# Full-precision products of the recurrent gates and of the sums of squares become products of split halves

**Profile.** How to read it: one execution, slowest core, us unless ns; L and a number is a source line. 1 busy time by engine, 2 the same in 40 slices (tenths; PEclk the granted TensorE clock), 3 DMA queues, 4 the chain that set the end, 5 groups by cost and what they waited for, 6 DMA issues and landing times.

```text
span 905.9 us, 14481 instructions
## 1 busy us (share of the span) xinstructions
PE 891.5 (98%) x5450; PEld 789.4 (87%) x5450; DVE 665.7 (73%) x1195; ACT 472.4 (52%) x802; POOL 34.0 (4%) x61
## 2 busy tenths in 40 slices
PE   8999999999999999999998999999999999999998
PEld 7899988999999888777886778889988899999886
DVE  6998764788886667765878877698853688888442
ACT  7667531576664424456646655475721566664220
POOL 0001000010000000000000000000000000100000
PEclk9999999999999999999998999999999999999999
DMA  7366533767664234221221021266623666675330
GB/s 253 120 158 173 127 113 104 197 176 186 171 195 134 87 116 152 104 73 67 93 94 47 1 94 47 93 162 167 172 87 98 185 177 185 186 180 153 108 127 35
DMA packets 21500, 117.69 MB, mean 130 GB/s; under 512 B 2640, under 2 KB 2768, under 8 KB 14160
## 3 DMA queue, kind: packets, MB, share of 16 engines
q1 hardware_dynamic: 16128, 88.32, 27.8%
q0 software_dynamic: 5328, 28.84, 16.0%
HBM read 86.74 MB, written 2.10 MB: 98 GB/s over the span
## 4 chain that ended last, share of the span: by engine, by line
PE 89%; DVE 4%; ACT 3%; DMA 2%; issue 2%; SPq 0%; DVEq 0%; ACTq 0%
PE bank L1421 29%; PE bank L1423 28%; PE bank L1422 28%; DMA w_lo<-raw 1%; PE bank L1641 1%; PE bank L1664 1%; PE bank L1603 1%; DVE ws_lo L931 1%; DMA x<-xT_dram 1%; ACT w_hi L537 1%; ACT w_lo L531 0%; PE bank L1654 0%; DVE t_lo L870 0%; PE bank L1577 0%; DVE sums L919 0%
## 5 line engine op out<-in xcount | busy, mean ns | idle before, releaser
L1421 PE MATMUL bank<-t_hi,w_hi 128*128 128x256 f32 (+1 forms) x848 | 253.7, 299 | 2.4 <-DMA w_lo<-raw 1.6
L1423 PE MATMUL bank<-t_hi,w_lo 128*128 128x256 f32 (+1 forms) x848 | 251.4, 297 | 0.0
L1422 PE MATMUL bank<-t_lo,w_hi 128*128 128x256 f32 (+1 forms) x848 | 251.2, 296 | 0.0
L1421 PEld LDWEIGHTS bank<-t_hi,w_hi 128*128 128x128 f32 x848 | 159.5, 188 | 9.3 <-DMA w_lo<-raw 1.7
L511 ACT ACTIVATE w_hi<-raw 128x1024 fp32r<-128x1024 f32 (+2 forms) x106 | 89.0, 888 | 149.9 <-PE bank L1423 149.9
L1422 PEld LDWEIGHTS bank<-t_lo,w_hi 128*128 128x128 f32 x848 | 159.2, 188 | 6.0 <-issue 0.5
L1423 PEld LDWEIGHTS bank<-t_hi,w_lo 128*128 128x128 f32 x848 | 159.4, 188 | 5.2
L1421 PE MATMUL bank<-act_hi,w_hi 128*128 128x512 f32 x352 | 137.1, 390 | 0.0
L1423 PE MATMUL bank<-act_hi,w_lo 128*128 128x512 f32 x352 | 137.1, 389 | 0.0
L1422 PE MATMUL bank<-act_lo,w_hi 128*128 128x512 f32 x352 | 137.0, 389 | 0.0
L858 DVE TENSOR_TENSOR w_lo<-raw,w_hi 128x1024 fp32r<-128x1024 f32 (+2 forms) x106 | 103.5, 1018 | 10.9 <-ACT w_hi L511 10.4
(11 more groups left out here) (216 smaller groups left out, 1550.5 us busy)
## 6 DMA issues: line engine op xcount, KB each, us to landing
raw<-w_in_dram SPq DMA_DIRECT2D x43, 1024.0 KB, 4.8
w_lo<-raw POOLq DMA_DIRECT2D x36, 768.0 KB, 5.7
raw<-w_out1b_dram SPq DMA_DIRECT2D x8, 768.0 KB, 4.5
raw<-w_qkv_dram SPq DMA_DIRECT2D x6, 1024.0 KB, 4.8
raw<-w_out2b_dram SPq DMA_DIRECT2D x8, 768.0 KB, 4.4
raw<-w_out1a_dram SPq DMA_DIRECT2D x8, 640.0 KB, 3.8
raw<-w_out2a_dram SPq DMA_DIRECT2D x8, 640.0 KB, 3.8
raw<-w_rnn_dram SPq DMA_DIRECT2D x4, 1024.0 KB, 4.8
```

The source lines that it names most:

```text
L1421: pe.matmul(dst, s_hi, m_hi, start=first, stop=False, skip_group_check=added)
L1422: pe.matmul(dst, s_hi, m_lo, start=False, stop=False, skip_group_check=added)
L1423: return pe.matmul(dst, s_lo, m_hi, start=False, stop=last, skip_group_check=added)
```

**Timings so far.**

- median of 3 runs: 906.05 us
- profiled execution, its own time: 907.83 us
- its span in the trace: 905.9 us
- TensorE (PE) busy: 891.5 us, 98%
- weight loads (PEld) busy: 789.4 us, 87%
- VectorE (DVE) busy: 665.7 us, 73%
- ScalarE (ACT) busy: 472.4 us, 52%
- chain that ended last, PE: 89%
- chain that ended last, DVE and ACT: 4% and 3%

**Task.**

```python
def rms_norm(x, g):
    xf = x.astype(jnp.float32)
    y = xf * lax.rsqrt(jnp.mean(xf * xf, axis=-1, keepdims=True) + EPS)
    return (y * g.astype(jnp.float32)).astype(x.dtype)
...
    xb = xc.reshape(B, S, N_RNN_BLOCKS, RNN_BLOCK)
    r = jax.nn.sigmoid((jnp.einsum('bsnc,ncd->bsnd', xb, w_a).reshape(B, S, D_RNN) + b_a).astype(jnp.float32))
    i = jax.nn.sigmoid((jnp.einsum('bsnc,ncd->bsnd', xb, w_x).reshape(B, S, D_RNN) + b_x).astype(jnp.float32))
...
    x = x + 0.5 * swiglu_ffn(rms_norm(x, ffn1_norm[l]), ffn1_w_in[l], ffn1_w_out[l])
    h = rms_norm(x, mix_norm[l])
...
    x = x + 0.5 * swiglu_ffn(rms_norm(x, ffn2_norm[l]), ffn2_w_in[l], ffn2_w_out[l])
```

**Patch.** The ones, the summed squares, the block-diagonal weights and the channels are split. A gate is now three products of halves instead of one fp32 product. A sum of squares is two products (the ones have no low half). ScalarE gets the copies and VectorE the subtractions for it. The sums move in TensorE's order: the first from three quarters through the first tile of the second chunk to the middle of that chunk's second tile, the second from between the first two recurrent tiles to the middle of the second, and the third from the last quarter of the first chunk to its end. In the second feed-forward VectorE takes the reciprocal behind its first combination of blocks instead of ahead of it. The halves lie in memory that is free at that time: those of the squares over the factor and over the squares themselves, those of the gates in the later places of the queries and keys.

```diff
+        sq_sum_hi = nc.alloc_sbuf_tensor_at("sq_sum_hi", [P, SEQ], F32R, offset=RSTD_AT)
+        sq_sum_lo = nc.alloc_sbuf_tensor_at("sq_sum_lo", [P, SEQ], F32R, offset=SQ_SUM_AT)
...
+        bd_hi = region("bd_hi", [P, 2 * RT * P], F32R, places["kT"])
+        bd_lo = region("bd_lo", [P, 2 * RT * P], F32R, places["kT"] + 2 * KB2)
+        xc_hi = region("xc_hi", [P, 2 * SEQ], F32R, places["qT"])
+        xc_lo = region("xc_lo", [P, 2 * SEQ], F32R, places["qT"] + 2 * KB2)
...
             return t[:, bass.ds(k * n, n)]
+        def half_of(t, k):
+            return t[:, k % 2 * SEQ:(k % 2 + 1) * SEQ]
...
                 act.activation(sq[:, s * SEQ:(s + 1) * SEQ], tile(x, k), ACT.Square).then_inc(sq_made, 1)
+            def sum_highs(n):
+                act.wait_ge(sq_added, n * KT)
+                act.activation(sq_sum_hi[:, :], sq_sum[:, :], ACT.Copy).then_inc(sum_high, 1)
...
                     squares(EARLY_SQUARES, KT - 2)
+                else:
+                    sum_highs(3)
                 t_bases(f, 0)
...
                     act.wait_ge(consts_made, CONSTS_FIRST)
+                    act.activation(ones_r[:, :], ones[:, :], ACT.Copy).then_inc(ones_made, 1)
                     highs(c0 + 2, IN_COLS)
+                    sum_highs(1)
                     root(1)
...
             highs(C_RNN + 1, IN_COLS)
+            sum_highs(2)
             root(2)
+            def channel_highs(t):
+                act.wait_ge(xc_made, t + 1)
+                if t >= 2:
+                    act.wait_ge(gates_done, t - 1)
+                act.activation(half_of(xc_hi, t), tile(xc, t), ACT.Copy).then_inc(xc_high, 1)
...
+            act.wait_ge(bd_landed, 16)
+            act.activation(bd_hi[:, :], bd[:, :], ACT.Copy).then_inc(bd_high, 1)
             highs(C_RNN + 2, IN_COLS)
+            channel_highs(0)
             highs(C_RNN + 3, IN_COLS)
             sigmoids(0)
+            channel_highs(1)
             highs(C_QKV, MIX_COLS)
             sigmoids(1)
+            channel_highs(2)
             highs(C_QKV + 1, MIX_COLS)
             sigmoids(2)
+            channel_highs(3)
             highs(C_QKV + 2, MIX_COLS)
...
+            def sum_lows(n):
+                dve.wait_ge(sum_high, n)
+                dve.tensor_tensor(sq_sum_lo[:, :], sq_sum[:, :], sq_sum_hi[:, :].bitcast(F32), ALU.subtract).then_inc(sum_low, 1)
             def reciprocal_root(n):
...
                     lows(c0 + 2, IN_COLS)
+                    sum_lows(1)
                     t_made_of(f, 0)
...
                 else:
+                    sum_lows(3)
+                    t_made_of(f, 0)
                     reciprocal_root(3)
-                    t_made_of(f, 0)
                     lows(c0 + 2, IN_COLS)
...
             lows(C_RNN + 1, IN_COLS)
+            sum_lows(2)
             reciprocal_root(2)
...
+            def channel_lows(t):
+                dve.wait_ge(xc_high, t + 1)
+                dve.tensor_tensor(half_of(xc_lo, t), tile(xc, t), half_of(xc_hi, t).bitcast(F32), ALU.subtract).then_inc(xc_low, 1)
             dve.wait_ge(consts_made, CONSTS_ALL)
...
                 convolve(t)
+                if t == 0:
+                    dve.wait_ge(bd_high, 1)
+                    dve.tensor_tensor(bd_lo[:, :], bd[:, :], bd_hi[:, :].bitcast(F32), ALU.subtract).then_inc(bd_low, 1)
                 if t >= 1:
                     variance(t - 1)
+                channel_lows(t)
             lows(C_QKV + 2, MIX_COLS)
...
-                pe.wait_ge(sq_added, n * KT)
-                pe.wait_ge(consts_made, CONSTS_FIRST)
-                pe.matmul(bank[SUM_BANKS[n - 1]][:, :], ones[:, :], sq_sum[:, :], start=True, stop=True).then_inc(sum_done, 1)
+                pe.wait_ge(ones_made, 1)
+                pe.wait_ge(sum_low, n)
+                pe.matmul(bank[SUM_BANKS[n - 1]][:, :], ones_r[:, :], sq_sum_hi[:, :], start=True, stop=False)
+                pe.matmul(bank[SUM_BANKS[n - 1]][:, :], ones_r[:, :], sq_sum_lo[:, :], start=False, stop=True).then_inc(sum_done, 1)
...
                         pe.wait_ge(low_made, lows_through(c) - 1 + k // (KT // 2))
-                    if f == 1 and k == KT - 2:
-                        sum_squares(3)
                     pe.wait_ge(h_low, 2 * KT * f + k + 1)
...
                         in_tile(f, c, g, (k,))
+                if f == 1:
+                    sum_squares(3)
...
                 pe.wait_ge(low_made, lows_through(c))
-                if meanwhile:
-                    in_tile(f, c, 0, range(KT - 2))
-                    meanwhile()
-                    in_tile(f, c, 0, range(KT - 2, KT))
-                else:
-                    in_tile(f, c, 0)
+                in_tile(f, c, 0)
                 if c - C_FFN[f] == PLAIN[f] - 1:
                     pe.wait_ge(root_made, (1, 3)[f])
-                in_tile(f, c, 1)
+                if meanwhile:
+                    in_tile(f, c, 1, range(KT // 2))
+                    meanwhile()
+                    in_tile(f, c, 1, range(KT // 2, KT))
+                else:
+                    in_tile(f, c, 1)
...
-            def recurrent(t, gate):
+            def recurrent(t, gate, meanwhile=None):
...
                         pe.wait_ge(h_low, KT + k + 1)
+                    if k == KT // 2 and meanwhile:
+                        meanwhile()
                     mm = product(bank[6 * (t % 2) + gate][:, :], weights(t % 2, (2 * k + gate) * P),
...
-                pe.wait_ge(xc_made, t + 1)
+                pe.wait_ge(xc_low, t + 1)
                 if t == 0:
-                    pe.wait_ge(bd_landed, 16)
+                    pe.wait_ge(bd_low, 1)
                     pe.wait_ge(col_made, 1)
...
                 for w in range(2):
-                    mm = pe.matmul(bank[GATE_BANKS[w]][:, :], bd[:, bass.ts(w * RT + t, P)], tile(xc, t), start=True, stop=True)
+                    mm = product(bank[GATE_BANKS[w]][:, :], parts(bd_hi, bd_lo, (w * RT + t) * P, P),
+                                 (half_of(xc_hi, t), half_of(xc_lo, t)), True, True)
                 mm.then_inc(gates_done, 1)
             recurrent(0, 0)
-            sum_squares(2)
-            recurrent(0, 1)
+            recurrent(0, 1, lambda: sum_squares(2))
             recurrent(1, 0)
```

More of the change, by code:

```diff
@@ L143, in sem @@
             return stack.enter_context(nc.semaphore(name))
+        RSTD_AT = -(-nc.sbuf_base // 32) * 32
         rstd = sb("rstd", [P, SEQ])
+        SQ_SUM_AT = -(-nc.sbuf_base // 32) * 32
         sq_sum = sb("sq_sum", [P, SEQ])
@@ L159, in build @@
         spare = sb("spare", [P, 3])
+        ones_r = sb("ones_r", [P, P], F32R)
         tiles_at = -(-nc.sbuf_base // 128) * 128
@@ L273, in build @@
         h_high, h_low = sem("h_high"), sem("h_low")
+        ones_made, sum_high, sum_low = sem("ones_made"), sem("sum_high"), sem("sum_low")
         sum_done, root_made, rstd_made = sem("sum_done"), sem("root_made"), sem("rstd_made")
@@ L280, in build @@
         xr_done, xr_taken, gate_taken, xc_made = sem("xr_done"), sem("xr_taken"), sem("gate_taken"), sem("xc_made")
+        bd_high, bd_low, xc_high, xc_low = sem("bd_high"), sem("bd_low"), sem("xc_high"), sem("xc_low")
         gates_done, sigm_made = sem("gates_done"), sem("sigm_made")
```

**Effect.** The edit hardly moved the run time (-0.38%).

The changed kernel took 902.48 us, the median of 7 runs (901.87 to 903.76), beside 905.86 us before in runs on the same chip: 3.4 us less, ratio 0.9962 with a 95% interval of 0.9952 to 0.9972, that is 2.5 to 4.3 us less. The forecast was 903.7 us with a range from 902.5 to 905.3 us.

The account below looks back on a forecast made before the run. The prediction took TensorE, 98% busy, as the bound: 906.05 us less 2.6 us of passes plus a 0.4 us stall gives 903.8 us, or 903.7 us with shorter steps; 8 in 10 between 902.5 and 905.3 us.

Parts of the forecast that it names:

- The passes: On TensorE, split products save 0.35 us at each of four gate pairs and 0.4 us at each of three sums: 2.6 us.
- the stream behind a full-precision block: TensorE's steps behind each full-precision block, 0.23 instead of 0.226 us, may shorten too: 903.7 instead of 903.8 us.
- The stall at the first gates: First gates wait for VectorE's column copy, ending at 375.8 when they would start at 375.3: 0.3 to 0.5 us lost.
- the delays on VectorE: Ahead of the column copy: later second sum 2.4 us, low halves of block weights 1.2 us and channels 0.7 us.
- The end of the plain chunks: VectorE runs some 0.7 us later; its first low part, ended at 52.77 and wanted at 53.85, just fits.

**Why the prediction was right in its direction and too small in its gain.**

The main cause of the measured gain is the shorter stay of the changed products on TensorE, which is 98% busy and had the gates and sums in an unbroken stream: by the traces 2.8 us, beside 3.4 us measured. With everything else of the change kept, but the products put back to full precision, the kernel took 905.93 us, as before (ratio 1.0002, 0.9993 to 1.001); with the products too it took 902.48 us. That run also takes out the 16 instructions that the split gates add to TensorE's stream. With the products split and 16 instructions taken out elsewhere, in the warm-up, the kernel still took 902.97 us beside 905.87 us, 2.9 us less (1.6 to 3.8 us). The forecast failed in two steps, a stall that it added and a late transfer that it did not have.

**The passes: right.** The forecast had 0.35 us for each of four pairs of gates and 0.4 us for each of three sums, 2.6 us. The two traces give 0.41 us and 0.38 to 0.40 us, 2.8 us; the 0.06 us more per pair are in the main the stream behind a full-precision block, which ran slower for some 2 us. The forecast had named that and given it 0.1 us in all; it was some 0.2 us. The trace lists two passes for a full-precision product, and its 0.86 us are 3.8 times the 0.227 us of a pass of split halves.

**The stall at the first gates, 0.3 to 0.5 us: wrong, it was none.** The forecast had the first pair of gates wait for VectorE's column copy, which the added work on VectorE would delay. The first gates began 0.23 us behind the product ahead of them (375.63 to 375.86), in step, and again so with the copies and subtractions kept and the products at full precision (375.95 to 376.18). The step that failed added the delays on VectorE, 2.4 + 1.2 + 0.7 = 4.3 us, as if its queue had had no idle time. The column copy came 3.98 us later than before by the clock (375.49 against 371.51), of which 0.6 us was TensorE itself standing later in that execution, so 3.4 us. The later sum did cost VectorE 2.3 us by the same count (its reciprocal started at 359.74 before and at 362.66 now). But from its write of `xrp` to the second chunk's low half it took 1.20 us (366.70 to 367.90) where it had taken 1.87 us (363.79 to 365.66), 0.46 us of that a wait for ScalarE that it now came too late for. And the two added subtractions took 1.73 us from the start of the first to the start of what follows, not 1.9 us. The copy was done 0.37 us ahead of the gates. The rows of this, before and then after:

```profile
359.74 3.35 DVE L875 RECIPROCAL rstd<-rstd 128x512 f32<-128x512 f32 x1 [0.97 <-ACT rstd L523]
...
363.79 0.69 DVE L1204 TENSOR_TENSOR xrp<-bank,rstd 128x512 f32<-128x512 f32 x1
```

```profile
362.66 3.35 DVE L917 RECIPROCAL rstd<-rstd 128x512 f32<-128x512 f32 x1 [2.71 <-ACT rstd L544]
...
366.70 0.69 DVE L1249 TENSOR_TENSOR xrp<-bank,rstd 128x512 f32<-128x512 f32 x1
...
367.90 2.35 DVE L896 TENSOR_TENSOR w_lo<-raw,w_hi 128x1024 fp32r<-128x1024 f32 x2
```

**The end of the plain chunks: right.** The forecast said that 0.7 us more on VectorE just fits; the products that need its first low part started at 53.84 us, without a wait.

**A late weight transfer: not in the forecast.** The kernel before waits 1.3 us near 640 us, in both of its profiles, for a transfer that lands after 7.0 and 7.2 us; the changed kernel does not wait, and it lands after 5.9 us. With the gates split alone the kernel gained 2.85 us (905.79 to 902.94 us, 2.0 to 4.1 us by the interval), not the 1.6 us of their passes, and 1.4 us of it between 640 and 646 us of the trace. What differs is where a 16,384-byte packet of an instruction queue falls: 1.2 and 2.2 us behind the transfer's issue before, at the issue after. The kernel before with its warm-up of 12 products recast as 16, which adds the same 16 instructions and leaves the arithmetic behind it, shows that such a shift is enough: the packet moved to the issue, the transfer landed after 5.7 us, and the wait was gone. That kernel as a whole was slower (907.56 us), since its warm-up lasted longer and another transfer, at 80 us, now landed after 7.5 us with a wait of 1.5 us. The shift is not the whole of it: with 16 instructions taken out of the changed kernel's warm-up the packet was again 1.3 us behind the issue, but the transfer landed after 6.6 us, TensorE waited 0.3 us, and its stream lost 0.6 us there, not the 1.3 to 1.5 us that the change had gained. With the sums split alone, which adds no instructions, TensorE did not wait at this transfer either, and its stream gained 1.1 us there. So the wait goes with the change, and how much of it is by the instructions' place stays open between 0.6 and 1.4 us. That the packet itself makes the transfer late is by association.

**Given back near 279 us: not in the forecast.** In all four profiles with the sums' copies and subtractions a weight transfer lands after 6.1 or 6.2 us instead of 5.7 us, TensorE waits 0.3 us and the stream loses 0.4 us; in the four without them it does not. A packet on the other instruction queue, q14, moved there with it. That link is by association and was not tested by a shift of its own.

The sum by the traces is then 2.8 us of passes, 1.3 us for the late transfer, and 0.4 us back: 3.7 us, against 3.4 us (2.5 to 4.3 us) measured. The sum leaves out smaller differences between the two profiles: the changed kernel's stood 0.5 us later at 50 us, apart from what its first sum gained, and it gained 0.3 us more near 785 us and again near 830 us. What lies behind these stays open. The forecast of 2.4 us was short by the transfer and by the stall that did not come; that the passes less the 0.4 us given back also come to 2.4 us is luck, since the 0.4 us lay elsewhere. Its range reached 1 us beyond the passes, to 902.5 us, and stopped 0.02 us above the measured median.

**What to carry to other kernels.**

On a TensorE that bounds the kernel, a full-precision product is worth splitting when its whole stay is longer than the passes that take its place: here 0.86 us against 0.68 us for a gate and 0.45 us for a sum, with the copies and subtractions on engines that have room. Before delays on another engine are added up to a stall, take off the idle time that stands in its queue between them. And where transfers have little slack, an edit that leaves the arithmetic as it is can gain or lose a microsecond at a transfer, as the warm-up of 16 products did at two transfers, so a gain of that size is better tried with such a shifted kernel beside it.

**What the runs showed of the hardware that was not expected.**

- A 16 KB packet of an instruction queue that starts 1.2 to 2.2 us behind the issue of a 768 KB transfer goes with a landing of 6.3 to 7.2 us (five profiles), and one that starts at the issue with 5.7 to 5.9 us (three profiles). Such a packet is not needed for a late landing: with the sums split alone a transfer one chunk earlier landed after 6.4 us with none between its issue and its landing.
- In the warm-up, ahead of the trace's first record of full clock (at 5.8 to 12.2 us), full-precision passes of 64 columns stood as far apart as passes of 128 columns, 0.213 us, and passes of 256 columns 0.427 us. In the second profile of the kernel before, where that record starts at 6.39 us, the passes of 128 columns behind it stood 0.112 us apart. Each has a weight load of its own; what sets the 0.213 us stays open.
- In one profile of the kernel before, and in that with the sums alone, most of a stretch of the attention (480 to 487 us) ran at half clock (granted 0.56 and 0.59), which cost 1.9 us in each; in the other profiles the same work ran at full clock (granted 1.00). In the stretch from 471 to 478 us ahead of it TensorE was busy 5.72 of 7.00 us in both profiles of the kernel before, and the clock of only one of them fell. What decides it stays open.
